# Turning the mixer's and the residual's rows in two halves between projection chunks

### What does this kernel compute?

```python
# mixer outputs: o_ssm (256 columns), o_mla (384), o_nsa (384)
y = concat([rmsnorm(o, g) for o, g in groups])        # a norm of its own for each group
h = h + y @ w_out
# cross_attn(h, mem, ...)
q = (rmsnorm(h, g_x) @ wq)                            # 4 heads of 256
k, v = split(rmsnorm(mem, g_mem) @ wkv)
p = softmax32(q @ k.T * 256 ** -0.5)
h = h + (p @ v) @ wo
# rmsnorm(x, g) = x * rsqrt(mean(x * x) + 1e-6) * g
```

### Which lines change?

- The transposes of the state-space output and its gate product (`yr`, `gl`) come before the last attention outputs and before `mv0`; the skip add and the GELU ahead of them move into the loop over the heads.
- The scaled mixer rows are turned two tiles at a time, `yT0` and `yT1` between the two chunks of `mv1`, `yT2` and `yT3` behind it; the first chunk of `wo0` waits for `yT1` only. ScalarE scales the first 128 tokens and VectorE the others.
- The residual is turned unscaled, straight from `h`: `xT0` and `xT1` between the two chunks of `wo1`, `xT2` and `xT3` inside a new `first_query`, token half by token half, between products of `xq0`.
- The norm's scale of each token goes into the softmax: ScalarE's exponential takes `rstd / 16` as its scale, and the negated maximum is multiplied by the same.

```diff
+_job("yr", "dve")
+_job("gl", "act")
 _job("mv0_0", "act")
 _job("mv0_1", "act", 12)
-_job("yr", "dve")
-_job("gl", "act")
+for _i in range(2):
+    _job(f"yT{_i}", "dve")
 _job("mv1_0", "act")
 _job("mv1_1", "act", 14)
-for _i in range(4):
+for _i in range(2, 4):
     _job(f"yT{_i}", "dve")
 for _i in range(2):
     _job(f"wo{_i}_0", "dve")
     _job(f"wo{_i}_1", "dve", 16 + 2 * _i)
-for _i in range(4):
-    _job(f"xT{_i}", "dve")
+    for _k in range(2):
+        _job(f"xT{2 * _i + _k}", "dve")
...
-            def transpose_rows(stage):
-
-                for i in range(4):
-                    wait_free(pe, l, f"{stage}T{i}")
+            def turn_blocks(stage, src, tiles, t):
+
+                for i in tiles:
+                    if t == 0:
+                        wait_free(pe, l, f"{stage}T{i}")
                     b = bank(f"{stage}T{i}")
                     for k in range(2):
-                        for t in range(TT):
-                            f = (2 * i + k) * P
-                            ins = pe.transpose(b[:, (k * TT + t) * P:(k * TT + t + 1) * P], row[:, t, f:f + P], ident)
-                    finish(f"{stage}T{i}", ins)
+                        f = (2 * i + k) * P
+                        ins = pe.transpose(b[:, (k * TT + t) * P:(k * TT + t + 1) * P], src[:, t, f:f + P], ident)
+                    if t == TT - 1:
+                        finish(f"{stage}T{i}", ins)
+
+            def transpose_rows(stage, src=row, tiles=range(4)):
+
+                for i in tiles:
+                    for t in range(TT):
+                        turn_blocks(stage, src, (i,), t)
...
-            def tokens_out(stage, c0, x_up, x_lo):
-
-                for part in range(2):
+            def tokens_out(stage, c0, x_up, x_lo, parts=range(2)):
+
+                for part in parts:
...
+                def first_query():
+
+                    up, lo = split_chunk(19)
+                    wait_free(pe, l, "xq0")
+
+                    def block(m, k):
+                        w = slice(k * 256 + m * P, k * 256 + (m + 1) * P)
+                        return split_product(pe, bank("xq0")[:, m * T:(m + 1) * T], up[:, w], lo[:, w],
+                                             colr[:, k, :], xor[:, k, :], k == 0, k == KD - 1)
+
+                    wait_drained(pe, l, "wo1_0")
+                    turn_blocks("x", h, (2, 3), 0)
+                    wait_drained(pe, l, "xT1")
+                    block(0, 0)
+                    block(0, 1)
+                    wait_drained(pe, l, "wo1_1")
+                    turn_blocks("x", h, (2, 3), 1)
+                    block(0, 2)
+                    block(0, 3)
+                    for k in range(4, KD):
+                        if k % 2 == 0:
+                            wait_drained(pe, l, f"xT{k // 2}")
+                        block(0, k)
+                    for k in range(KD):
+                        ins = block(1, k)
+                    finish("xq0", ins)
...
-                outputs(HEADS - 1)
-
-                tokens_out("mv0", MEM_VALUES, colr, memr)
 
                 pe.wait_ge(ys_ready[l], 1)
                 wait_free(pe, l, "yr")
@@ -1415,19 +1449,24 @@
                         ins = mm(bank("gl")[:, t * T:(t + 1) * T], uT[:, k, t * P:(t + 1) * P], glu[:, k, :],
                                  start=(k == 0), stop=(k == 1))
                 finish("gl", ins)
-                tokens_out("mv1", MEM_VALUES + 2, colr, memr)
-
+                outputs(HEADS - 1)
+                tokens_out("mv0", MEM_VALUES, colr, memr)
+                tokens_out("mv1", MEM_VALUES + 2, colr, memr, (0,))
                 pe.wait_ge(row_ready[l], 4)
-                transpose_rows("y")
+                transpose_rows("y", row, (0, 1))
+                tokens_out("mv1", MEM_VALUES + 2, colr, memr, (1,))
+                transpose_rows("y", row, (2, 3))
+                wait_drained(pe, l, "yT1")
+                tokens_out("wo0", 15, colr, xor, (0,))
                 wait_drained(pe, l, "yT3")
-                tokens_out("wo0", 15, colr, xor)
-                tokens_out("wo1", 17, colr, xor)
-
-
-                pe.wait_ge(row_ready[l], 6)
-                transpose_rows("x")
-                for i in range(XH):
-                    features_out(f"xq{i}", 19 + i, colr, xor, "x" if i == 0 else None)
+                tokens_out("wo0", 15, colr, xor, (1,))
+                tokens_out("wo1", 17, colr, xor, (0,))
+                wait_drained(pe, l, "wo0_1")
+                transpose_rows("x", h, (0, 1))
+                tokens_out("wo1", 17, colr, xor, (1,))
+                first_query()
+                for i in range(1, XH):
+                    features_out(f"xq{i}", 19 + i, colr, xor)
...
+                        if m == XH - 1:
+                            act.wait_ge(ys_pre[l], 2)
+                            A(uT[:, :, :], uT[:, :, :], ACT.Gelu_apprx_tanh).then_inc(ys_ready[l], 1)
...
-                def memory_values(m):
-                    for t in range(TT):
-                        wait_tile(act, l, f"mv{m}_{t}")
-                        drained(A(xv[:, t, m * 512:(m + 1) * 512], bank(f"mv{m}_{t}")[:, :], ACT.Copy))
-
-                act.wait_ge(ys_pre[l], 2)
-                A(uT[:, :, :], uT[:, :, :], ACT.Gelu_apprx_tanh).then_inc(ys_ready[l], 1)
-                layer_chunk_upper(act, l, MEM_VALUES + 2)
-                memory_values(0)
+                def memory_values(m, t):
+                    wait_tile(act, l, f"mv{m}_{t}")
+                    drained(A(xv[:, t, m * 512:(m + 1) * 512], bank(f"mv{m}_{t}")[:, :], ACT.Copy))
+
                 wait_tile(act, l, "gl")
                 drained(A(pt[:, 0, :], bank("gl")[:, :], ACT.Tanh, scale=0.5))
+                layer_chunk_upper(act, l, MEM_VALUES + 2)
+                memory_values(0, 0)
+                act.wait_ge(rstd_ready[l], 3)
+                for s, (a, n) in enumerate(((0, 256), (256, 384), (640, 384))):
+                    ins = A(row[:, 0, a:a + n], row[:, 0, a:a + n], ACT.Copy, scale=rstd[:, 2 * s:2 * s + 1])
+                ins.then_inc(row_ready[l], 1)
+                memory_values(0, 1)
                 layer_chunk_upper(act, l, MEM_VALUES + 3)
-                act.wait_ge(rstd_ready[l], 3)
-                for t in range(TT):
-                    for s, (a, n) in enumerate(((0, 256), (256, 384), (640, 384))):
-                        ins = A(row[:, t, a:a + n], row[:, t, a:a + n], ACT.Copy, scale=rstd[:, 2 * s + t:2 * s + t + 1])
-                    ins.then_inc(row_ready[l], 1)
                 layer_chunk_upper(act, l, 15)
-                memory_values(1)
-                transposes_upper(l, "y", C_OUT)
-                for c in range(16, 21):
+                transposes_upper(l, "y", C_OUT, (0, 1))
+                memory_values(1, 0)
+                layer_chunk_upper(act, l, 16)
+                transposes_upper(l, "y", C_OUT, (2, 3))
+                memory_values(1, 1)
+                for c in range(17, 19):
                     layer_chunk_upper(act, l, c)
-                scale_rows(4)
-                transposes_upper(l, "x", C_XN)
+                transposes_upper(l, "x", C_XN, (0, 1))
+                layer_chunk_upper(act, l, 19)
+                layer_chunk_upper(act, l, 20)
+                transposes_upper(l, "x", C_XN, (2, 3))
...
-                                bias=xnm[:, 2 * i + t:2 * i + t + 1], scale=0.0625, accum_out=xsum[:, 2 * i + t:2 * i + t + 1])
+                                bias=xnm[:, 2 * i + t:2 * i + t + 1], scale=xsc[:, t:t + 1], accum_out=xsum[:, 2 * i + t:2 * i + t + 1])
...
+                    if i == HEADS - LEAD - 1:
+                        dve.wait_ge(g_free[l], 8)
+                        for c in range(2):
+                            dve.scalar_tensor_tensor(uT[:, c, :], uT[:, c, :], cols[:, C_D + c:C_D + c + 1], yb[:, c * T:(c + 1) * T],
+                                                     ALU.mult, ALU.add).then_inc(ys_pre[l], 1)
...
+                layer_chunk_lower(dve, l, MEM_VALUES + 2)
+                dve.wait_ge(rstd_ready[l], 3)
+                for s, (a, n) in enumerate(((0, 256), (256, 384), (640, 384))):
+                    ins = dve.tensor_scalar(row[:, 1, a:a + n], row[:, 1, a:a + n], rstd[:, 2 * s + 1:2 * s + 2], None, ALU.mult)
+                ins.then_inc(row_ready[l], 1)
...
+                def add_half(stage, n, t):
+                    wait_tile(dve, l, f"{stage}{n}_{t}")
+                    hs = h[:, t, n * 512:(n + 1) * 512]
+                    drained(tt(hs, hs, bank(f"{stage}{n}_{t}")[:, :], ALU.add))
+
+                def half_squares(stage, n, t):
+                    settled(f"{stage}{n}_{t}")
+                    hs = h[:, t, n * 512:(n + 1) * 512]
+                    return squares(hs, w1f[:, t * D + n * 512:t * D + (n + 1) * 512], ssh[:, 2 * n + t:2 * n + t + 1])
+
+                def row_mean():
+                    link(tt(ss[:, 0:2], ssh[:, 0:2], ssh[:, 2:4], ALU.add))
```

(42 more changed lines are left out.)

### What did one profiled run look like?

How to read it: one execution, slowest core, us unless ns; L and a number is a source line. 1 busy time by engine, 2 the same in 40 slices (tenths; PEclk the granted TensorE clock), 3 DMA queues, 4 the chain that set the end, 5 groups by cost and what they waited for, 6 DMA issues and landing times.

```text
span 1817.0 us, 24339 instructions
## 1 busy us (share of the span) xinstructions
PE 1689.5 (93%) x8492; PEld 1412.2 (78%) x8492; DVE 1360.3 (75%) x1515; ACT 1086.0 (60%) x1204; POOL 204.6 (11%) x234
## 2 busy tenths in 40 slices
PE   6899888999988997978999999999999999999995
PEld 5778786788876886866888888888888888888784
DVE  5866545444468755545898899899999999999895
ACT  4355443344344554424777777777777777777773
POOL 1843000000037410002000000000000000000200
PEclk8999999999999999978999999999999999999998
DMA  9401342855532123226999999999999999999992
GB/s 359 151 24 70 139 139 93 337 187 186 187 135 93 47 94 139 93 104 248 375 367 386 380 360 383 382 386 381 373 385 374 372 386 373 376 374 361 411 373 92
DMA packets 68697, 475.94 MB, mean 262 GB/s; under 512 B 7543, under 2 KB 9079, under 8 KB 13976
## 3 DMA queue, kind: packets, MB, share of 16 engines
q1 hardware_dynamic: 63816, 453.01, 65.4%
q0 software_dynamic: 4816, 22.08, 3.1%
HBM read 461.82 MB, written 13.24 MB: 261 GB/s over the span
## 4 chain that ended last, share of the span: by engine, by line
PE 81%; DVE 8%; ACT 4%; POOL 3%; issue 2%; DMA 2%; DVEq 0%; POOLq 0%; ACTq 0%; SPq 0%
PE bank L429 23%; PE bank L431 23%; PE bank L430 23%; ACT upper L468 1%; POOL big L2124 1%; PE bank L611 1%; DVE lower L453 1%; DMA skewed_bias<-big 1%; PE bank L1366 1%; DVE xel L943 1%; POOL small L2124 1%; DVE lower L474 1%; PE bank L1436 1%; PE bank L1457 1%; PE bank L1256 1%
## 5 line engine op out<-in xcount | busy, mean ns | idle before, releaser
L474 DVE TENSOR_TENSOR lower<-ring,upper 128x2048 fp32r<-128x2048 f32 x369 | 845.3, 2292 | 145.0 <-ACT upper L468 131.6
L468 ACT ACTIVATE upper<-ring 128x2048 fp32r<-128x2048 f32 x369 | 706.2, 1915 | 115.4 <-PE bank L431 109.1
L429 PE MATMUL bank<-upper,xeu 128*128 128x512 f32 x896 | 360.9, 403 | 6.5 <-DVE xel L943 3.4
L431 PE MATMUL bank<-upper,xel 128*128 128x512 f32 x896 | 351.5, 392 | 0.0
L430 PE MATMUL bank<-lower,xeu 128*128 128x512 f32 x896 | 350.6, 391 | 0.0
L429 PE MATMUL bank<-upper,htu 128*128 128x512 f32 x536 | 209.7, 391 | 4.9 <-DVE htl L957 3.4
L431 PE MATMUL bank<-upper,htl 128*128 128x512 f32 x536 | 208.8, 389 | 0.0
L430 PE MATMUL bank<-lower,htu 128*128 128x512 f32 x536 | 208.7, 389 | 0.0
L429 PEld LDWEIGHTS bank<-upper,xeu 128*128 128x128 f32 x896 | 168.9, 189 | 39.1 <-DVE lower L474 4.1
L431 PEld LDWEIGHTS bank<-upper,xel 128*128 128x128 f32 x896 | 168.9, 188 | 36.2
L430 PEld LDWEIGHTS bank<-lower,xeu 128*128 128x128 f32 x896 | 169.4, 189 | 32.0
(11 more groups left out here) (375 smaller groups left out, 2574.3 us busy)
## 6 DMA issues: line engine op xcount, KB each, us to landing
ring<-in_weights SPq DMA_DIRECT2D x423, 1024.0 KB, 5.0
routed_rows<-g POOLq DMA_DIRECT2D x1, 4096.0 KB, 29.8
lp<-in_lparams POOLq DMA_DIRECT2D x1, 3634.5 KB, 11.7
lp<-in_lparams SPq DMA_DIRECT2D x1, 3584.0 KB, 29.6
memraw<-routed_rows POOLq DMA_DIRECT2D x7, 512.0 KB, 6.1
expert_rows<-xk POOLq DMA_DIRECT2D x7, 512.0 KB, 8.3
skewed_bias<-big SPq DMA_DIRECT2D x1, 1152.0 KB, 19.4
row<-in_mem SPq DMA_DIRECT2D x1, 1024.0 KB, 5.2
```

Of the source, the lines that this page charges most:

```text
L429: pe.matmul(to, x_up, w_up, start=start, stop=False, skip_group_check=True)
L431: return pe.matmul(to, x_lo, w_up, start=False, stop=stop, skip_group_check=True)
L468: act.activation(upper[:, q % 3, :], ring[:, q % RING, :], ACT.Copy).then_inc(done, 1)
L474: dve.tensor_tensor(lower[:, q % RING, :], ring[:, q % RING, :], f32(upper[:, q % 3, :]), ALU.subtract).then_inc(done, 1)
```

### How long did it take before?

| what | us |
|---|---|
| time, median of 3 runs (lowest, highest) | 1820.04 (1819.8, 1820.24) |
| the profiled execution | 1818.8 |
| its span in the trace | 1817.0 |
| TensorE busy in the span | 1689.5 |
| VectorE busy | 1360.3 |
| ScalarE busy | 1086.0 |
| GpSimd busy | 204.6 |
| mean granted TensorE clock, share of full | 0.968 |
| one lower part of a chunk on VectorE (line 453, x42) | 2.343 |
| one upper part of a chunk on ScalarE (line 449, x42) | 1.911 |

### Faster or slower?

Faster: a run takes 1.1% less time than it did.

| | before | after |
|---|---|---|
| time, median of 4 runs, us | 1820.14 | 1799.59 |
| lowest, highest | 1819.8, 1820.52 | 1798.65, 1801.07 |
| the profiled execution, us | 1818.8 | 1799.95 |
| its span, us | 1817.0 | 1798.0 |
| TensorE busy in the span, us | 1689.5 | 1686.8 |

The ratio is 0.9889, with a 95% interval of 0.9874 to 0.9905: 20.5 us less. It lies 1.6 us above the predicted 1798.

What follows compares the result with a forecast made beforehand. TensorE bounds the kernel except at three waits a layer; 9.6 us of waits plus 3.7 us of slow products, 13.3 us, less 2.3 us staying, gives 11 us a layer, 22 us in all: 1798 us, between 1791 and 1808.

Steps and rivals of the forecast that it cites:

- The waits on the path: Each layer: TensorE waits of 4.0 us before the residual's turning, 3.9 before output projection, 1.7 inside memory values; 9.6 us.
- What stays: Residual's last half, turned only after its add, and copies for the queries' second half: 2.3 us a layer stay.
- The clock: Behind the waits: about ten products at 0.43 not 0.23 us, 16 residual transposes at 3.48 not 1.7; 3.7 us a layer.
- Overlap: Mixer's squares, power and scaling go under memory values, lower parts under projection chunks of about 5.5 us; first two waits go.
- The sum: Both layers' stretches: 11 us a layer gained, 22 us in all, giving 1798 us.
- The other side: Five turning points a layer each wait about 3 us for VectorE and ScalarE pieces: about 1829 us; slower, chance 0.03.

### Why was the prediction right, and which terms were off?

The kernel became faster by 20.5 us because TensorE no longer stands still in the middle of each layer. From the last state product of the heads to the cross-attention scores it needs 104.8 us in both layers, where it needed 114.8 and 115.8 us. Of these 21.0 us, 13.4 us are waits that are gone and 7.6 us are products that no longer run at half clock behind a wait.

**The waits on the path.** The prediction put 9.6 us of TensorE's waits a layer on the path: 4.0 us ahead of the residual's turning, 3.9 us ahead of the output projection, 1.7 us inside the memory values. That held. With only the mixer's part of the change the kernel took 1808.2 us against 1820.0 us and kept the 4.0 us; with only the residual's part it took 1813.6 us and kept the other two. The two gains of the stretch, 11.7 and 8.2 us, add to nearly the whole 21.0 us; in the kernel's time they are 11.8 and 6.4 us, 18.2 of 20.5 us.

**What stays.** The prediction left 2.3 us a layer, all of it at the residual's last half. This is the term that was mis-sized, and its near hit is in part luck: 2.9 us stay, and only 1.2 us of them at the residual (0.3 us ahead of its last tiles, 0.9 us for their copies). Another 0.5 us are left of the 1.7 us inside the memory values, which the prediction took as gone, and 1.2 us are a new wait that the prediction did not see. It comes from the GELU, moved into the loop over the heads: with the mixer's rows in halves and the GELU in its old place it was absent. The timeline of after shows it, ScalarE first:

```profile
172.34 1.28 ACT L1664 ACT_TABLE_LOAD   x1
175.47 0.63 ACT L1664 ACTIVATE uT<-uT 128x512 f32<-128x512 f32 x1 [1.84 <-DVE uT L2054]
176.00 0.58 ACT L1666 ACTIVATE xk<-bank 128x512 f32<-128x512 f32 x1
176.48 0.86 ACT L1670 ACTIVATE pt<-bank 128x384 f32<-128x384 f32 x2
```

```profile
177.01 0.43 PE L1389 MATMUL bank<-vs,pt 128*128 128x64 f32 x2 [1.17 <-ACT pt L1670]
```

ScalarE loads the GELU's table, waits for VectorE's skip add, 1.84 us of idle time ahead of the GELU (the add had stood behind a chunk's lower part until 174.56 us), and then does the key copy and the probability copies in its fixed order. TensorE waits 1.17 us for the latter. The prediction had looked at the order of VectorE and ScalarE only from the memory values on.

**The clock.** The prediction took 3.7 us a layer for products at half clock: about ten at 0.43 us in place of 0.23 us, and 16 transposes at 3.48 us. What the waits do not explain of the stretch is 3.3 and 4.3 us in the two layers, 7.6 us against 7.4 us, so the sum was right. Its terms were less even: in the kernel before, eight products behind the 3.9 us took 0.43 us in layer one and eleven in layer two, and 16 transposes at full clock take 1.91 us, not the 1.7 us of the prediction. The cause was tested: with four products of a constant put into each of the two long waits of the kernel before, and nothing else, the granted clock behind them stayed at 1.00 in place of 0.91 and 0.87 and the kernel took 1815.3 us against 1820.8 us. That is 5.5 us less with the other engines' work unchanged. In the stretches it is 5.3 us, and 0.7 us a layer more went into a new wait for the residual's copies, which half clock had hidden: 6.7 of the 7.6 us. With eight products in each wait, which overran it, the work of the stretch without filler and waits came to 100.8 us a layer, as in the changed kernel (100.9 us), where the kernel before has 104.2 and 105.2 us. By the Trainium skill, TensorE: Matmul & The Clock Gate, section What's actually happening, the array passes half of its clock pulses unless recent activity releases them, 1.2 in place of 2.4 GHz. By that rule a wait costs more than its length, and the traces agree: 0.43 us and 0.23 us for a product of 512 columns.

**Overlap.** The prediction said that the mixer's chain of squares, power and scaling goes under the memory values, and the lower parts under projection chunks. Both had to be: with the gate product early but the rows turned at once the kernel took 1819.1 us against 1820.0 us, and with the rows in halves but the gate product late 1822.5 us against 1820.9 us. In the first the copies had no product to go under (2.9 us of wait), in the second the rows were scaled too late (4.4 us). For the residual the prediction put the norm's way out and the halving side by side, and the runs weigh them: with the norm in the softmax scale and all rows turned at once, the waits at the residual fell from 4.0 to 1.9 us a layer, with the halves to 1.2 us; the two stretches together were 7.9 and 8.2 us shorter.

**The sum.** 11 us a layer were forecast, 10.0 and 11.0 us came in the stretches. The spans differ by 2 us less. Of that, 1.3 us were lost ahead of the first stretch and 1.0 us between the two. In between the change lengthens the exponentials, but at no cost: TensorE's next product with a weight chunk starts 21.9 us behind the first score product in both kernels. The distance from there to the next stretch varies by itself: it is 371.7 us in the kernel before, 372.7 us in the changed one, and 372.7 and 373.8 us in the two with fillers, whose code there is that of the kernel before. The opening's 12 bias products took 4.63 us in the traces of the kernel before, of the mixer's part, and of the mixer's rows turned at once, and 7.99 us in the six others, two of which (the fillers) share all code of that place with the kernel before. So it varies from one trace to the next and is not the change's; why was not tried.

**The other side.** The feared way was VectorE and ScalarE falling behind with more small pieces, 3 us at each of five turning points. The largest wait at the turning of rows is the 0.9 us for the residual's last copies; the 1.2 us behind the GELU are the same kind of delay in another place.

### What carries over to other kernels?

A norm between two projections can stand with its whole chain on TensorE's path, here for 4.0 us a layer. Take it out algebraically (turn raw rows, and put the scale where TensorE doesn't wait for it, here the softmax), or start it a projection earlier and let the turning ride between chunks. Starting earlier and splitting are two halves of one step and can measure as nothing when tried one at a time. Price a wait of about 4 us on TensorE at more than its length (here 7.9 us of long waits a layer cost 3.3 and 4.3 us more), and look at what the moved piece pushes back on the engine that now carries it.

### What did the hardware show?

- Two waits of 3.9 and 4.0 us cost a further 3.3 us in layer one and 4.3 us in layer two, since products behind them ran at 0.43 us in place of 0.23 us. The wait of 1.7 us ahead of `mv1`'s second chunk was followed by products at 0.23 us.
- The same wait can end either way. With the mixer's rows scaled early and turned at once, a wait of 2.9 us ahead of the output projection was followed by no slow product in layer one (granted clock 1.00 over 9 us) and by thirteen in layer two (0.62). What decided it was not tried.
- Keeping TensorE busy with products whose result nobody reads made the kernel 5.5 us faster. A float32 product of 128 x 512 is two instructions of 0.43 us, 0.86 us in all, so a filler is easily made twice too long: with eight products in each wait in place of four the kernel took 6.0 us more than the kernel without any.
- An exponential of 128 x 256 with its scale from a column in place of a constant takes 0.559 us in place of 0.470 us on ScalarE (medians of 16). By the Trainium skill, ScalarE: Activation LUTs, section What ACT_TABLE_LOAD costs, each such operand adds about 93 ns; the traces agree with 89 ns.
